# Low parts of eight mix units a layer: DVE subtraction replaced by an ACT negation and two adding transfers

## The chip, the cores and the metric

The kernel runs on one core of one Trainium2 chip. The metric is the device time of one execution in microseconds (us). The engines are named as in the profile: PE (TensorE, matmuls; PEld are its weight loads), DVE (VectorE), ACT (ScalarE), POOL (GpSimd), SP (SyncE, which here only issues transfers). SPq, ACTq and POOLq are the engines' own instruction queues, where transfers are issued.

## The reference

Two layers of a decoder trunk on x of 512 tokens by 1024 channels, all in float32. Each layer is a half-step SwiGLU FFN (1024 to 2816 and back), a token mixer, and a second half-step FFN; an RMS norm stands ahead of each. The mixer computes one wide projection of its normalised input and cuts it into branches:

```python
h = rms_norm(x, mix_norm[i])
z = h @ w_in[i]                      # columns: q, k, v | u_b, v_b | c | gates
y_a = dilated_attention_mixture(q, k, v)
y_b = spatial_gating(gelu(u_b), gelu(v_b), ...)    # layer norm of v_b, then a causal 128x128 mix
y_c = multiscale_pool(c, c_w[i], c_scale[i])       # trailing means over 2, 4, 8, 16 tokens
merged = sum of sigmoid(gates) * (y @ w_proj)
x = x + merged @ w_out[i]
```

## The kernel before

Activations lie transposed in SBUF (channels on partitions, 512 tokens in the free dimension). Every weight matrix is cut into **units** of 1024 rows by 256 columns, a tile of 128x2048 float32 (1 MB). A float32 product is made of three products in the format fp32r, which keeps fewer bits: with hi the rounded operand and lo = value - hi, it is w_hi*x_hi + w_hi*x_lo + w_lo*x_hi. A unit is thus 2 column halves x 8 row blocks x 3 = 48 matmuls of 128x512 (in the two VB units 96 of 128x256).

Each unit goes through a chain over two slots, s = 0 and 1, of the tiles raw, w_hi and w_lo:

- SP loads it into raw[s] (`load`, L370 to L382). It first waits for split_made of the unit that was in that slot.
- ACT rounds it: w_hi[s] <- raw[s] (`split` in the scalar block, L963 to L970). It waits for the load and for unit_done of the unit that used the slot two units before.
- DVE subtracts: w_lo[s] <- raw[s] - w_hi[s] (`split` in the vector block, L1418 to L1425), and signals split_made.
- PE waits for split_made (`unit`, L549) and runs the matmuls into PSUM; the last one signals unit_done. Before the first it waits until DVE or ACT has emptied the PSUM bank (`begin`).

There is no planner. The order on each engine is the order of its program, written out by hand, and semaphores tie the engines together. Each engine takes its instructions strictly in order.

The units of the mix stage are, in order, C0, C1 (pooling branch), UB0, UB1 (u_b), VB0, VB1 (v_b), V0, V1, V2 (values), and then the ones of queries and keys, gates and projections. Around them:

- The norm of the mixer's input is not applied to the input. PE sums squares behind C0 (`norm_sums`), DVE and ACT make rstd from it (`inverse_root`, L1518, and `root`, L1016), and each result is scaled by rstd as DVE takes it from PSUM.
- DVE's trailing sums for the four pooling groups (`pool_sums`, L1777) stand between the evacuation of C0, C1 and UB0; PE's pooling product (`pool_out`) follows UB0 and UB1.
- ACT's gelu of UB0 and UB1 (L1256) waits for DVE's evacuation, and ACT's steps for VB0 and VB1 stand behind the gelu of UB0 and of UB1. Its gelu of VB0 and VB1 reads PSUM directly (L1265).
- The layer norm of v_b follows VB1: statistics on DVE, a square root on ACT (L1276), ahead of ACT's step for V1; DVE normalises, splits V1, and scales.
- POOL builds the attention masks at the start of the program. In each layer it has one instruction, the causal mask of w_sT (L530), which needs ACT's copy at L1237.
- ACT issues five loads of parameters of 256 KB each (L1224 to L1230) at the start of the mix stage, ahead of its step for C1.

Of the kernel before, what the change touches and what calls it, by code (L numbers as in the profile page):

```python
# [18 lines left out]
F32 = mybir.dt.float32  # L19
# [6 lines left out]
P = 128  # L26
# [49 lines left out]
def trunk(nc, x, ffn1_norm, ffn1_w_gate, ffn1_w_up, ffn1_w_down, mix_norm, w_in, b_gate, b_ln_g,  # L76
# [46 lines left out]
    with ExitStack() as ctx:  # L123
# [176 lines left out]
        s_made = sem("s_made")  # L300
        s_hi_made = sem("s_hi_made")
        s_ready = sem("s_ready")

        block = ctx.enter_context(nc.Block())

# [3 lines left out]
        PHASE = 6 * 2 * 3 * KD  # L309
        SCORES_AT = (10, 48, 86, 124, 162, 194, 226, 258)  # L310
        TURNS_AT = (38, 76, 114, 152, 185, 217, 249, 281)
        MASK_STEPS = 1 + P // RES + (RES - 1) + 6 * RES


# [3 lines left out]

        SUMS_AT = D - P
        OUT_BANKS = (0, 2, 0, 1)  # L320

        def index7(n):

# [156 lines left out]
        @block.gpsimd  # L480
        def _(pool):
            def fill(t, c):
                nc.gpsimd.memset(t, c).then_inc(consts_made, 1)
            fill(ident[:, :], 0.0)
            fill(ones[:, :], 1.0)
            pool.wait_ge(consts_made, 2)
            nc.gpsimd.affine_select(out=ident[:, :], in_=ident[:, :], compare_op=ALU.not_equal, fill=1.0,
                                    base=0, pattern=[[-1, P]], channel_multiplier=1).then_inc(consts_made, 1)
            fill(masks[:, :], 0.0)
            pool.wait_ge(consts_made, 4)  # L490

            nc.gpsimd.memset(masks[:, NEAR + P:KEYS], MASKED).then_inc(mask_step, 1)
            n = 1
            for d in range(0, P, RES):
                m2 = masks[:, NEAR + P:KEYS]
                pool.wait_ge(mask_step, n)
                nc.gpsimd.affine_select(out=m2, in_=m2, compare_op=ALU.not_equal, fill=0.0, base=-d,
                                        pattern=[[-1, P]], channel_multiplier=1).then_inc(mask_step, 1)
                n += 1
            pool.wait_ge(mask_step, n)  # L500
            for r in range(1, RES):
                nc.gpsimd.tensor_copy(masks[:, r * KEYS + NEAR + P:(r + 1) * KEYS], masks[:, NEAR + P:KEYS]).then_inc(mask_step, 1)
                n += 1
            for r in range(RES):


                near = masks[:, r * KEYS + P:r * KEYS + NEAR]
                for sign, base_ in ((1, r - P), (-1, P + WINDOW0 - r)):
                    nc.gpsimd.affine_select(out=near, in_=near, compare_op=ALU.is_ge, fill=MASKED, base=base_,
                                            pattern=[[-sign, 2 * P]], channel_multiplier=RES * sign).then_inc(mask_step, 1)  # L510
                    n += 1
                    pool.wait_ge(mask_step, n)

                ends = masks[:, r * KEYS:r * KEYS + P]
                for sign, base_, fill_ in ((1, r, MASKED), (-1, WINDOW0 - r, MASKED), (-1, 3 * P - 1 - r, 0.0)):
                    nc.gpsimd.affine_select(out=ends, in_=ends, compare_op=ALU.is_ge, fill=fill_, base=base_,
                                            pattern=[[-sign, P]], channel_multiplier=RES * sign).then_inc(mask_step, 1)
                    n += 1
                    pool.wait_ge(mask_step, n)

                m1 = masks[:, r * KEYS + NEAR:r * KEYS + NEAR + P]
                nc.gpsimd.affine_select(out=m1, in_=m1, compare_op=ALU.is_ge, fill=MASKED, base=0,
                                        pattern=[[-1, P]], channel_multiplier=1).then_inc(mask_step, 1)
                n += 1
            assert n == MASK_STEPS
            for layer in range(DEPTH):

                pool.wait_ge(side_evacuated[1], 4 + layer * 4 + (2 * layer + 1) * (PART_PAIRS[2][1] - PART_PAIRS[1][0]))

                nc.gpsimd.affine_select(out=w_sT[:, :], in_=w_sT[:, :], compare_op=ALU.is_ge, fill=0.0, base=0,  # L530
                                        pattern=[[0, KB], [1, CHUNK]], channel_multiplier=-1).then_inc(w_sT_made, 1)

        @block.tensor
        def _(pe):
# [422 lines left out]
        def _(act):  # L957
# [2 lines left out]
                                            "pT_written", "head", "merged", "unit7", "l0", "l1", "l2", "t", "s")}  # L960
            slot = [0]

            def split(k=UNIT_K, n=UNIT_N, parts=1):  # L963

                s = slot[0]
                slot[0] = 1 - s
                act.wait_ge(raw_loaded[s], counts[f"raw{s}"].next(16 * parts))

                act.wait_ge(unit_done, counts["unit"].now(2))
                nc.scalar.activation(w_hi[s][:, 0:k * n], raw[s][:, 0:k * n], ACT.Copy).then_inc(hi_made, 1)  # L970

            def taken(s):
# [47 lines left out]
                    nc.scalar.activation(cols, cols, ACT.Sqrt)  # L1020
                nc.scalar.activation(rstd[:, :], rstd[:, :], ACT.Sqrt).then_inc(std_made, 1)

            def step(k=UNIT_K, n=UNIT_N, parts=1):

                split(k, n, parts)
                counts["unit"].next()

            widths = [k1 - k0 for k0, k1 in DOWN_K]
# [191 lines left out]
            for layer in range(DEPTH):  # L1220
# [9 lines left out]
                act.dma_start(ln_b[:, :], b_ln_b[bass.ds(layer, 1)].rearrange("a s -> (a s)").partition_broadcast(P)).then_inc(params_loaded, 16)  # L1230


                step()
                root(norm_cols)
                counts["ev0"].next()
                act.wait_ge(side_done[1], counts["sd1"].next())
                nc.scalar.activation(w_sT[:, :], side[1][:, 0:KB * P], ACT.Copy).then_inc(side_evacuated[1], 1)  # L1237

                step()
                counts["ev1"].next()  # L1240

                def pool_hi(s):
# [8 lines left out]
                    mm.then_inc(yc_hi_made, 1)  # L1251

                for u in range(2):
                    step()
                    act.wait_ge(evacuated[u], counts[f"ev{u}"].next())
                    nc.scalar.activation(pair(ub, u), pair(ub, u), ACT.Gelu).then_inc(gelu_made, 1)  # L1256
                    pool_hi(u)
# [1 line left out]

                act.wait_ge(rstd_made, 2 + layer * 3)  # L1260
                for u in range(2):
                    step()
                    act.wait_ge(unit_done, counts["unit"].now(2))
                    for t in range(TILES):
                        mm = nc.scalar.activation(vb[:, t * BW + u * UNIT_N:t * BW + (u + 1) * UNIT_N],  # L1265
                                                  psum[u][:, t * UNIT_N:(t + 1) * UNIT_N], ACT.Gelu,
                                                  scale=norm_cols[:, t:t + 1])
                    mm.then_inc(evacuated[u], 1)
                    counts[f"ev{u}"].next()
# [15 lines left out]

                for u in range(GROUPS):

                    step(parts=1 if u < GROUPS - 1 else 2)
                    counts[f"ev{u % 2}"].next()
                take_values(0)  # L1290
                counts["sd0"].next()
# [107 lines left out]

        @block.vector  # L1400
        def _(dve):
            counts = {k: Count() for k in ("unit", "hi", "step", "h_hi", "sq", "acc", "side0", "side1", "std", "rstd",
                                           "silu", "act_hi", "gelu", "ln_std", "yc_hi", "yb_hi", "exp",
                                           "head", "gate", "merged", "pooled", "y", "half", "scored_b", "unit7",
                                           "l0", "l1", "l2", "s_hi", "t", "acc_hi")}
# [12 lines left out]
            def split(k=UNIT_K, n=UNIT_N):  # L1418

                s = slot[0]  # L1420
                slot[0] = 1 - s
                dve.wait_ge(hi_made, counts["hi"].next())
                a = slice(0, k * n)
                nc.vector.tensor_tensor(w_lo[s][:, a], raw[s][:, a], w_hi[s][:, a].bitcast(F32),  # L1424
                                        ALU.subtract).then_inc(split_made, 1)  # L1425

            def step(k=UNIT_K, n=UNIT_N):

# [345 lines left out]
            for layer in range(DEPTH):  # L1774
# [27 lines left out]

                for u in range(2):
                    if u == 0:
                        split()
                        inverse_root(True)
                        for i in range(4):
                            nc.vector.memset(c_pad[:, i * CP:i * CP + PAD], 0.0)
                        for s in range(2):
                            nc.vector.memset(sums[s][:, 0:PAD], 0.0)  # L1810
                    done()
                    c2 = c_pad[:, 2 * u * CP:2 * (u + 1) * CP].rearrange("p (c s) -> p c s", s=CP)[:, :, PAD:CP]
                    v_ = evac(u, scaled(c2, u))
                    dve.wait_ge(evacuated[u], v_)

                    pool_sums(2 * u)
                    split()
                    pool_sums(2 * u + 1)

                for u in range(2):  # L1820
                    if u == 1:
                        split()
                    done()
                    evac(u, scaled(two(pair(ub, u)), u))
                    if u == 1:

                        counts["side1"].next()
                        counts["se1"].next()
                    yc_lo_part(u)
                    counts[f"side{u}"].next()  # L1830
                for u in range(2):
                    split()
                    counts["unit"].next()
                    counts[f"ev{u}"].next()

# [15 lines left out]
                                                 ln_mv[:, 2 * t:2 * t + 1], ln_rs[:, t:t + 1], ALU.subtract, ALU.mult)  # L1851
                chain(i_)

                split()
                vb4 = vb[:, :].rearrange("p (t c) -> p t c", c=BW)
                dve.wait_ge(params_loaded, 16 * 5 + layer * (16 * 5))
                chain(nc.vector.tensor_tensor(vb4, vb4, ln_g[:, :].unsqueeze(1).broadcast_to([P, TILES, BW]), ALU.mult))
# [31 lines left out]

                for u in range(GROUPS):  # L1890
                    if u > 0:
                        split()
                    if u == 2:
                        gating(0)
                        counts["side0"].next(2)
# [175 lines left out]
```

## Time and profile before

| | |
|---|---|
| Time, median of 2 runs | 2287.62 us (2287.34 to 2287.9) |
| Span of the profiled execution | 2285.9 us |
| PE busy | 2275.0 us (100%), 13549 matmuls |
| PEld busy | 1998.1 us (87%) |
| DVE busy | 1529.1 us (67%), 1721 instructions |
| ACT busy | 849.6 us (37%), 937 instructions |
| POOL busy | 30.8 us (1%), 70 instructions |
| Granted PE clock, mean | 0.999 |
| DMA | 222.68 MB, mean 97 GB/s |

The span runs from the first to the last instruction of the profiled execution; the time of a run also holds what lies around it. A busy PE is no more than a PE with a matmul in flight, since matmuls overlap. The first mix stage begins with the unit C0 at about 361 us, and the nine units from C0 to V2 end at about 468 us.

### The profile page before, as it was taken

Reading aid. Unit: us, or ns where it says so; the run is one execution under the profiler, and the core shown is the slowest. Engines: PE = TensorE matmul, PEld = TensorE weight load, DVE = VectorE, ACT = ScalarE, POOL = GpSimd, SP = SyncE. Lnnn points to the kernel's source line nnn. Section 1 sums busy time; section 2 is a strip of 40 time slices with the busy share of each in tenths; the row PEclk is TensorE's granted clock in tenths of the full one; section 3 lists DMA queues with packets and bytes.
Section 4 is the critical chain, followed back from the end, with each engine's and each line's share of the span. In section 5 each row is a group of like instructions: output and inputs, shape, how many; then the busy total and the mean of one; then the engine's idle time right before and its main releaser. Section 6 shows DMA issues by size and latency. Waiting matters only on the chain.

```text
span 2285.9 us, 31530 instructions
## 1 busy us (share of the span) xinstructions
PE 2275.0 (100%) x13549; PEld 1998.1 (87%) x13549; DVE 1529.1 (67%) x1721; ACT 849.6 (37%) x937; POOL 30.8 (1%) x70
## 2 busy tenths in 40 slices
PE   9999999999999999999999999999999999999998
PEld 7898998888888888989888989889888888899897
DVE  6895977455544568959668959665554355698694
ACT  5343433323522334424334434332244224344342
POOL 5000000000000000000000000000000000000000
PEclk9999999999999999999999999999999999999999
DMA  5324233322222423323223333332212333233232
GB/s 162 97 93 129 75 111 115 93 74 66 79 83 87 129 85 100 111 92 112 94 90 112 94 111 94 110 115 84 83 51 79 96 118 99 79 108 128 75 113 72
DMA packets 231393, 222.68 MB, mean 97 GB/s; under 512 B 4208, under 2 KB 229600, under 8 KB 231264
## 3 DMA queue, kind: packets, MB, share of 16 engines
q1 hardware_dynamic: 225744, 215.29, 30.0%
q10 hardware_dynamic: 5520, 5.51, 0.7%
q8 instruction: 100, 1.64, 0.3%
q14 instruction: 29, 0.24, 0.0%
HBM read 218.69 MB, written 2.10 MB: 97 GB/s over the span
## 4 chain that ended last, share of the span: by engine, by line
PE 99%; DVE 1%; ACT 0%; issue 0%; DVEq 0%; POOL 0%; POOLq 0%
PE psum L571 56%; PE psum L623 16%; PE side L623 12%; PE psum L837 6%; PE psum L771 2%; PE side L571 1%; PE psum L583 1%; PE side L894 1%; PE side L854 1%; PE side L874 0%; PE side L879 0%; PE side L781 0%; PE side L753 0%; PE side L862 0%; PE psum L698 0%; PE side L792 0%
## 5 line engine op out<-in xcount | busy, mean ns | idle before, releaser
L571 PE MATMUL psum<-h_hi,w_hi 128*128 128x512 f32 x944 | 369.5, 391 | 0.2 <-DVE wide L1446 0.2
L571 PE MATMUL psum<-h_hi,w_lo 128*128 128x512 f32 x944 | 367.4, 389 | 0.0
L571 PE MATMUL psum<-h_lo,w_hi 128*128 128x512 f32 x944 | 367.3, 389 | 0.0
L1424 DVE TENSOR_TENSOR w_lo<-raw,w_hi 128x2048 fp32r<-128x2048 f32 (+2 forms) x127 | 248.4, 1956 | 100.2 <-ACT w_hi L970 99.4
L970 ACT ACTIVATE w_hi<-raw 128x2048 fp32r<-128x2048 f32 (+2 forms) x127 | 208.6, 1642 | 246.9 <-PE psum L571 219.8
L623 PE MATMUL psum<-s_hi,hi 128*128 128x256 f32 x1024 | 289.8, 283 | 0.0
L623 PE MATMUL psum<-s_lo,hi 128*128 128x256 f32 x1024 | 289.8, 283 | 0.0
L571 PE MATMUL psum<-act_hi,w_lo 128*128 128x512 f32 x704 | 273.9, 389 | 0.0
L1068 ACT ACTIVATE hi<-t_sum 128x1536 fp32r<-128x1536 f32 (+1 forms) x128 | 134.2, 1055 | 264.7 <-DVE t_sum L1608 264.7
L571 PE MATMUL psum<-act_hi,w_hi 128*128 128x512 f32 x576 | 224.1, 389 | 0.0
L571 PE MATMUL psum<-act_lo,w_hi 128*128 128x512 f32 x576 | 224.1, 389 | 0.0
L623 PE MATMUL psum<-s_hi,t_lo 128*128 128x256 f32 x768 | 217.3, 283 | 0.0
L623 PE MATMUL side<-s_lo,hi 128*128 128x256 f32 x768 | 217.3, 283 | 0.0
L623 PE MATMUL side<-s_hi,hi 128*128 128x256 f32 x768 | 217.3, 283 | 0.0
L571 PEld LDWEIGHTS psum<-h_hi,w_hi 128*128 128x128 f32 x944 | 177.2, 188 | 37.8 <-issue 0.7
L571 PEld LDWEIGHTS psum<-h_lo,w_hi 128*128 128x128 f32 x944 | 177.2, 188 | 37.3 <-issue 0.7
L571 PEld LDWEIGHTS psum<-h_hi,w_lo 128*128 128x128 f32 x944 | 177.2, 188 | 36.8
L623 PEld LDWEIGHTS psum<-s_hi,hi 128*128 128x128 f32 x1024 | 196.6, 192 | 0.0
L623 PEld LDWEIGHTS psum<-s_lo,hi 128*128 128x128 f32 x1024 | 196.6, 192 | 0.0
L1489 DVE SCALAR_TENSOR_TENSOR xT<-psum,xT 128x1024 f32<-128x1024 f32 x53 | 64.9, 1224 | 139.6 <-PE psum L571 139.3
L571 PEld LDWEIGHTS psum<-act_hi,w_lo 128*128 128x128 f32 x704 | 132.1, 188 | 27.4
L623 PEld LDWEIGHTS side<-s_hi,hi 128*128 128x128 f32 x768 | 147.4, 192 | 0.3
(272 smaller groups left out, 4342.2 us busy)
## 6 DMA issues: line engine op xcount, KB each, us to landing
raw<-in_ffn_w_up_dram SPq DMA_DIRECT2D x44, 1024.0 KB, 5.4
raw<-in_ffn_w_gate_dram SPq DMA_DIRECT2D x43, 1024.0 KB, 5.4
raw<-in_w_in_dram SPq DMA_DIRECT2D x42, 1024.0 KB, 5.3
raw<-in_ffn_w_down_dram SPq DMA_DIRECT2D x32, 1024.0 KB, 5.2
raw<-in_ffn_w_down_dram SPq DMA_DIRECT2D x16, 768.0 KB, 4.5
raw<-in_w_in_dram SPq DMA_DIRECT2D x24, 512.0 KB, 4.2
raw<-in_w_out_dram SPq DMA_DIRECT2D x8, 1024.0 KB, 5.3
raw<-in_w_proj_b_dram SPq DMA_DIRECT2D x8, 512.0 KB, 3.5
```

Source lines behind the costliest of these rows:

```text
L571: mm = nc.tensor.matmul(dst[:, c * S:(c + 1) * S], l[:, a], r[:, b], start=first and k == ks[0] and n == 0, stop=last and k == ks[-1] and ...
L583: mm = nc.tensor.matmul(o, l[:, k * P:(k + 1) * P], r[:, k * S:(k + 1) * S], start=(k == 0 and n == 0), stop=(k == KD - 1 and n == 2))
L623: mm = nc.tensor.matmul(o[:, col:col + HALF], l(k), r[:, b], start=k == 0 and n == 0, stop=k == KH - 1 and n == 2)
L771: mm = nc.tensor.matmul(d, l[:, k * S + t * P:k * S + (t + 1) * P], r[:, b], start=(k == 0 and m == 0), stop=(k == KD - 1 and m == 2))
L837: mm = nc.tensor.matmul(psum[0][:, c * S:(c + 1) * S], l[:, k * UNIT_N + c * P:k * UNIT_N + (c + 1) * P], r[:, k * S:(k + 1) * S], start=( ...
L854: nc.tensor.matmul(outs[b][h * HQ:(h + 1) * HQ, col:col + k1 - k0], t[rows_of(b), q + h * HQ:q + (h + 1) * HQ], t[rows_of(b), k + k0:k + k ...
L894: mm = nc.tensor.matmul(side[1][rows_of(b), KEYS + q0:KEYS + q1], v[:, col:col + HEAD_DIM], pT[b][:, c0:c0 + q1 - q0], start=(m == 0), sto ...
L970: nc.scalar.activation(w_hi[s][:, 0:k * n], raw[s][:, 0:k * n], ACT.Copy).then_inc(hi_made, 1)
L1068: nc.scalar.activation(dst, src, ACT.Copy).then_inc(hi_made, 1)
L1424: nc.vector.tensor_tensor(w_lo[s][:, a], raw[s][:, a], w_hi[s][:, a].bitcast(F32), ALU.subtract).then_inc(split_made, 1)
L1489: i_ = nc.vector.scalar_tensor_tensor(x_, src, scale, x_, ALU.mult, ALU.add)
```

## The change

For eight units a layer, C1 to V2, the low part is made in another way. ACT first writes -raw, rounded to fp32r, into w_lo in two halves, each with its own signal, and then the high part as before. POOL waits for each half and issues a transfer of 512 KB from raw to that half of w_lo which adds what it brings to what is there, so that w_lo becomes raw - w_hi. DVE no longer subtracts. It waits for the high part and for both transfers and writes one column with a memset, which signals split_made. The mask of w_sT on POOL now stands behind the transfers of the first of the eight units.

```diff
+        negative_made = sem("negative_made")
+        lo_added = [[sem(f"lo_added{s}{h}") for h in range(2)] for s in range(2)]
...
+        ADDED = 8
+        ADDED_SLOT = (1, 1)
...
@@ gpsimd
             for layer in range(DEPTH):
 
+                def low_parts(i):
+                    j = layer * ADDED + i
+                    s = (first_slot(layer) + i) % 2
+                    for h in range(2):
+                        a = slice(h * UNIT_K * P, (h + 1) * UNIT_K * P)
+                        pool.wait_ge(negative_made, 2 * j + h + 1)
+                        pool.dma_start(w_lo[s][:, a].bitcast(F32), raw[s][:, a], accum_op=ALU.add).then_inc(lo_added[s][h], 16)
+
+                low_parts(0)
                 pool.wait_ge(side_evacuated[1], 4 + layer * 4 + (2 * layer + 1) * (PART_PAIRS[2][1] - PART_PAIRS[1][0]))
 
                 nc.gpsimd.affine_select(out=w_sT[:, :], in_=w_sT[:, :], compare_op=ALU.is_ge, fill=0.0, base=0,
                                         pattern=[[0, KB], [1, CHUNK]], channel_multiplier=-1).then_inc(w_sT_made, 1)
+                for i in range(1, ADDED):
+                    low_parts(i)
...
@@ scalar
-            def split(k=UNIT_K, n=UNIT_N, parts=1):
+            def split(k=UNIT_K, n=UNIT_N, parts=1, added=False):
 
                 s = slot[0]
                 slot[0] = 1 - s
                 act.wait_ge(raw_loaded[s], counts[f"raw{s}"].next(16 * parts))
 
                 act.wait_ge(unit_done, counts["unit"].now(2))
+                if added:
+                    for h in range(2):
+                        a = slice(h * UNIT_K * P, (h + 1) * UNIT_K * P)
+                        nc.scalar.activation(w_lo[s][:, a], raw[s][:, a], ACT.Copy, scale=-1.0).then_inc(negative_made, 1)
                 nc.scalar.activation(w_hi[s][:, 0:k * n], raw[s][:, 0:k * n], ACT.Copy).then_inc(hi_made, 1)
...
@@ vector
+            def split_added():
+
+                s = slot[0]
+                slot[0] = 1 - s
+                dve.wait_ge(hi_made, counts["hi"].next())
+                n_ = counts[f"added{s}"].next(16)
+                for h in range(2):
+                    dve.wait_ge(lo_added[s][h], n_)
+                mark = 109 + counts["mark"].next()
+                nc.vector.memset(small[:, mark:mark + 1], 0.0).then_inc(split_made, 1)
...
-                step()
+                assert slot[0] == ADDED_SLOT[layer]
+                step(added=True)
...
-                        split()
+                        split_added()
```

In the mix stage the eight calls of `step` in the scalar block, from C1 to V2, become `step(added=True)`, and the eight calls of `split` for the same units in the vector block become `split_added()`, each in its old place. In both blocks the calls of the other units stay as they are.

## Rows read from the trace of the kernel before

**Rows 1.** First line of the page: the span of the profiled execution.

```profile
span 2285.9 us, 31530 instructions
```

**Rows 2.** Waits of PE over the whole span: who waited, for whom, us, times, longest.

```profile
...
PE psum L698 <- POOL ident L487: 1.7, 1, 1.7
PE side L598 <- DVE acc L1769: 1.3, 1, 1.3
```

**Rows 3.** Timeline of ACT, 345 to 480 us: start, us, line, operation, [idle before, releaser].

```profile
...
367.74 1.92 ACT L970 ACTIVATE w_hi<-raw 128x2048 fp32r<-128x2048 f32 x1 [1.93 <-issue]
...
375.34 1.91 ACT L970 ACTIVATE w_hi<-raw 128x2048 fp32r<-128x2048 f32 x1
384.91 1.92 ACT L970 ACTIVATE w_hi<-raw 128x2048 fp32r<-128x2048 f32 x1 [7.67 <-PE psum L571]
...
400.10 1.92 ACT L970 ACTIVATE w_hi<-raw 128x2048 fp32r<-128x2048 f32 x1
...
411.75 1.91 ACT L970 ACTIVATE w_hi<-raw 128x2048 fp32r<-128x2048 f32 x1
...
423.05 1.93 ACT L970 ACTIVATE w_hi<-raw 128x2048 fp32r<-128x2048 f32 x1
...
438.03 1.91 ACT L970 ACTIVATE w_hi<-raw 128x2048 fp32r<-128x2048 f32 x1
...
461.64 1.06 ACT L1272 ACTIVATE yb_hi<-wide 128x1024 fp32r<-128x1024 f32 x1 [3.04 <-DVE wide L1872]
```

**Rows 4.** Timeline of PE, first matmul of C1, UB0, UB1, VB0, VB1, V0, V1.

```profile
373.65 0.47 PE L571 MATMUL psum<-h_hi,w_hi 128*128 128x512 f32 x1
...
384.65 0.39 PE L571 MATMUL psum<-h_hi,w_hi 128*128 128x512 f32 x1
...
396.85 0.79 PE L571 MATMUL psum<-h_hi,w_hi 128*128 128x512 f32 x1
...
409.50 0.68 PE L771 MATMUL psum<-w_hi,h_hi 128*128 128x256 f32 x1
...
421.40 0.28 PE L771 MATMUL psum<-w_hi,h_hi 128*128 128x256 f32 x1
...
432.92 0.40 PE L571 MATMUL psum<-h_hi,w_hi 128*128 128x512 f32 x1
...
443.83 0.39 PE L571 MATMUL psum<-h_hi,w_hi 128*128 128x512 f32 x1
```

**Rows 5.** Timeline of DVE, 345 to 480 us.

```profile
...
373.43 0.16 DVE L1522 TENSOR_SCALAR small<-side 128x4 f32<-128x4 f32 x1 [1.45 <-PE side L609]
...
381.54 2.29 DVE L1424 TENSOR_TENSOR w_lo<-raw,w_hi 128x2048 fp32r<-128x2048 f32 x1
...
392.83 0.69 DVE L1784 TENSOR_TENSOR sums<-c_pad 128x512 f32<-128x512 f32 x1
...
408.38 1.23 DVE L1446 TENSOR_TENSOR ub<-psum,rstd 128x1024 f32<-128x1024 f32 x1 [4.04 <-PE psum L571]
```

**Rows 6.** Issues of DMA on the page, part 6: KB each, median us to landing.

```profile
...
raw<-in_w_in_dram SPq DMA_DIRECT2D x42, 1024.0 KB, 5.3
...
raw<-in_w_in_dram SPq DMA_DIRECT2D x24, 512.0 KB, 4.2
```

**Rows 7.** DMA in 365 to 373 us: queue of ACT, packets, MB, share.

```profile
...
q10 hardware_dynamic: 1488, 1.31, 49.0%
```

**Rows 8.** Timeline of PE: its last matmuls, start and us.

```profile
...
2277.60 0.60 PE L939 MATMUL psum<-ident,xT 128*128 128x128 f32 x4
```

**Rows 9.** Stretches at the end: us, busy PE, PEld, DVE, ACT, POOL, PEclk, DMA share, GB/s.

```profile
...
2279.00:2280.50 1.50, 0.00 (x0) 0.00 (x0) 1.50 (x3) 0.99 (x2) 0.00 (x0) 1.00 0.65 242
2281.00:2283.00 2.00, 0.00 (x0) 0.00 (x0) 0.21 (x1) 0.00 (x0) 0.00 (x0) 0.50 1.04 394
```

**Rows 10.** Timeline of PE, 1.5 to 10 us: the transposes ahead of the first unit.

```profile
...
1.74 3.25 PE L698 MATMUL psum<-ident 128*128 128x128 f32 x14 [1.74 <-POOL ident L487]
...
9.13 0.93 PE L698 MATMUL psum<-ident 128*128 128x128 f32 x7
```

More of the change, by code:

```diff
@@ L320, in trunk, with first_slot @@
         OUT_BANKS = (0, 2, 0, 1)
+        def first_slot(layer):
+            return ADDED_SLOT[layer]
         def index7(n):
@@ L1021, in root, with step @@
                 nc.scalar.activation(rstd[:, :], rstd[:, :], ACT.Sqrt).then_inc(std_made, 1)
-            def step(k=UNIT_K, n=UNIT_N, parts=1):
-                split(k, n, parts)
+            def step(k=UNIT_K, n=UNIT_N, parts=1, added=False):
+                split(k, n, parts, added)
                 counts["unit"].next()
@@ L1237, in _ @@
                 nc.scalar.activation(w_sT[:, :], side[1][:, 0:KB * P], ACT.Copy).then_inc(side_evacuated[1], 1)
-                step()
+                step(added=True)
                 counts["ev1"].next()
@@ L1253, in _ @@
                 for u in range(2):
-                    step()
+                    step(added=True)
                     act.wait_ge(evacuated[u], counts[f"ev{u}"].next())
@@ L1261, in _ @@
                 for u in range(2):
-                    step()
+                    step(added=True)
                     act.wait_ge(unit_done, counts["unit"].now(2))
@@ L1286, in _ @@
                 for u in range(GROUPS):
-                    step(parts=1 if u < GROUPS - 1 else 2)
+                    step(parts=1 if u < GROUPS - 1 else 2, added=u < GROUPS - 1)
                     counts[f"ev{u % 2}"].next()
@@ L1401, in _ @@
         def _(dve):
-            counts = {k: Count() for k in ("unit", "hi", "step", "h_hi", "sq", "acc", "side0", "side1", "std", "rstd",
+            counts = {k: Count() for k in ("unit", "hi", "mark", "added0", "added1", "step", "h_hi", "sq", "acc", "side0", "side1", "std", "rstd",
                                            "silu", "act_hi", "gelu", "ln_std", "yc_hi", "yb_hi", "exp",
@@ L1816, in _ @@
                     pool_sums(2 * u)
-                    split()
+                    split_added()
                     pool_sums(2 * u + 1)
@@ L1821, in _ @@
                     if u == 1:
-                        split()
+                        split_added()
                     done()
@@ L1831, in _ @@
                 for u in range(2):
-                    split()
+                    split_added()
                     counts["unit"].next()
@@ L1852, in _ @@
                 chain(i_)
-                split()
+                split_added()
                 vb4 = vb[:, :].rearrange("p (t c) -> p t c", c=BW)
@@ L1891, in _ @@
                     if u > 0:
-                        split()
+                        split_added() if u == 1 else split()
                     if u == 2:
```

## The prediction

> **What bounds the kernel now.** I read the page first and then the waits of TensorE (PE). In a span of 2285.9 us [rows 1] PE waited for others in only two places worth a microsecond, 1.7 and 1.3 us, both at the start of the program [rows 2]. So the time is the length of the stream of matmuls. Nothing that VectorE (DVE) or ScalarE (ACT) no longer does can shorten it, and an edit elsewhere is paid only where it makes PE wait. The third view was the timeline of ACT, DVE and PE over the first mix stage, to see how long before its first matmul each weight unit starts to be converted. I call the distance from the start of ACT's conversion to the unit's first matmul its lead. By [rows 3] and [rows 4]:
> - C1: 373.65 - 367.74 = 5.91 us. UB0: 384.65 - 375.34 = 9.31. UB1: 396.85 - 384.91 = 11.94. VB0: 409.50 - 400.10 = 9.40.
> - VB1: 421.40 - 411.75 = 9.65. V0: 432.92 - 423.05 = 9.87. V1: 443.83 - 438.03 = 5.80. V2 is converted when V0 has ended (443.83), and PE needs it a whole unit of V1 later, 10.9 us (443.83 - 432.92 is such a unit) and some transposes.
>
> C1 and V1 are short for different reasons. ACT comes to C1 only behind the last residual of the FFN, and to V1 only behind the square root of the layer norm.
>
> **What is removed.** Sixteen DVE subtractions of 2.29 us, eight a layer [rows 5]. Worth 0 us on the path, since PE waited for none of them. Memsets of one column take their place, 0 us as well.
>
> **What is added on ACT.** Two negated copies of 128x1024 a unit. The nearest row is a copy of that shape from SBUF to fp32r, 1.06 us [rows 3]. They stand ahead of the unit's high part, so the high part comes about 2 us later, but it now ends before the low part does and sets nothing. ACT has idle time before most conversions ([rows 3] shows 7.67 us before UB1's), so the 2 us hit no other unit; for C1 they push the root by 2 us, which in any case waits for DVE, below.
>
> **What is added on POOL and the DMA engines.** After each negated half POOL issues a transfer of 512 KB that adds raw onto it. No row shows a transfer issued by POOL, one from SBUF to SBUF, or one that adds. I bound T, the time from the end of the first negated half to the landing of the second transfer, for the pair together moves 1 MB. A plain load of 1 MB takes 5.3 us from issue to landing and one of 512 KB 4.2 [rows 6]. With the DMA engines full, they moved 394 GB/s [rows 9], so 1.05 MB takes 2.7 us of the 5.3, and 2.6 are fixed. Low end: the pair costs as one plain load, T = 5.3. High end: three passes (read raw, read the target, write), 2.6 + 3 x 2.7 = 10.6. I take two passes, because reads of both operands have to come in before the write and the write can run beside them, as the write of a plain load does: T = 2.6 + 2 x 2.7 = 8.0. The issue of the second half 1 us after the first lies inside this. A unit then needs 1.06 + T = **9.1 us** of lead (6.4 at the low end, 11.7 at the high end).
>
> On the price of such a transfer the Trainium skill says, in "DMA: Bandwidth & Descriptors", section on the anatomy of a GpSimd-issued DMA, that one costs about 2.0 us plus bytes over 436 GB/s, and in "Collectives: The Full Stack", Part 3, that an adding transfer reads two sources and so runs at half the rate. No run here shows either; together they would make T an estimated 6.8, and the sum below about 15 us where I get 29.
>
> **The waits that come with it.** DVE now waits for both landings in split_added, and its program is in order. Behind it stand, after C1, the inverse root and all that needs rstd; after UB1, the last pooling sums and the evacuation of UB0; after VB0, the evacuation of UB1. SP's loads wait for split_made too. At worst such a load starts with its neighbour unit, and 5.3 us fit into a unit of 10.9, so they are hidden (5.6 us spare), but they now run beside the transfers and share the engines. POOL itself has only the mask of w_sT in its queue, between C1's and UB0's transfers: 0 us, since PE needs w_sT far later, with V1.
>
> **Unit by unit, for T = 8.0.**
> - C1: 9.1 - 5.9 = 3.2. ACT's own five loads, 1.31 MB issued from 365 us on [rows 7], are worth 3.3 us of full engines and partly still run. I add 1.5: **4.7**.
> - UB0: DVE starts the inverse root when C1's low part has landed, thus with C1's first matmul. Before, from that DVE operation (373.43, [rows 5]) to UB0's conversion it was 1.9 us, so the lead is 11.0 - 1.9 = 9.1. UB1's load is issued at the same moment and overlaps by 2.3 us: I add 1.5 of need. Stall **1.5**.
> - UB1: need 9.1 + 2 for VB0's load beside it, lead 11.9: **0**. Landing 11.1 us after C1's end.
> - VB0: from the end of UB1's low part to VB0's conversion it was 400.10 - 392.83 = 7.3 us (pooling sums, evacuation, gelu, yc). So the conversion starts 18.4 us after C1's end, and PE comes to VB0 at 1.5 + 11.9 + 12.7 = 26.1. Lead 7.7: stall **1.4**.
> - VB1: DVE is free when VB0 starts; from UB1's evacuation to VB1's conversion it was 411.75 - 408.38 = 3.4 us, lead 11.9 - 3.4 = 8.5, need 9.1 + 0.4: stall **0.9**.
> - V0: lead 9.9 + 0.9, need 9.1 + 1.5: 0. V2: 0. V1: 9.1 - 5.8 = **3.3**, nothing runs beside it.
>
> Sum 11.8 a layer, 23.6 for two.
>
> The clock comes on top. After its last matmuls (to 2278.20, [rows 8]) PE was idle, and the granted clock was still 1.00 in 2279 to 2280.5 and 0.50, that is 1.2 for 2.4 GHz, from 2281 on [rows 9]. So it fell in a pause of PE that had begun some 2.5 us before. The pauses ahead of C1 and V1 would be longer. What such a fall costs no row shows directly. The nearest: the first 14 transposes of the program took 3.25 us and 7 of the same form later 0.93 [rows 10], so 14 should take 1.86: 1.4 us lost at a start from rest. Four stalls make 5.6 us. Ends: nothing, and 1.4 for every stall above zero (14 us). "TensorE: Matmul & The Clock Gate" (Trainium skill, Part 1) says the same in kind, that an idle array is put back to half rate; the rows decide the size here.
>
> Total 23.6 + 5.6 = 29 us: 2315 us against the profiled span of 2285.9. The median of the runs shown, 2287.6, lies 1.7 us above that span, and I carry this over: **2317 us**, 1.3% slower. A change under 2%, 45.8 us, counts here as none, which is about what a measurement can tell.
>
> **Rivals.**
> 1. Everything is hidden. If T is at its low end of 5.3 or below, only C1 (0.5 to 2) and V1 (0.6) stall: 2 to 5 us, 2290 to 2293. For it: the loads' 5.3 us. Against: an addition must read its target as well. Chance 0.12.
> 2. Slow transfers make the POOL path the bound of the mix stage (the other side). Place: the chain negated half, transfer, PE. At T = 10.6 the stalls are C1 7.3, UB0 4.1, UB1 0, VB0 4.0, VB1 3.5, V1 5.9, thus 24.8 a layer and 49.5 in all, with 14 for the clock 63.5: 2351 us, 2.8% slower. At T = 14, with every transfer slower still, about 2385. The line of 2% is crossed at T of about 9.3. For it: nothing in the trace bounds the start of a POOL transfer, and loads share the engines. Against: two passes account for an addition, and each chain but C1's and V1's starts early in a unit. Chance 0.38.
> 3. It gets faster because DVE does less in a stage where it is busy. PE waits for DVE nowhere in this stage [rows 2], so only a matmul stream that ran faster beside a quieter DVE could do that. Nothing shows such a thing; its gain would be under 2 us. Chance of over 2% faster 0.01.
> That the low parts are not computed by the transfers at all is excluded by the code, since DVE waits for both.
>
> **How the numbers follow.** Forecast (a slowdown of 5 to 45 us, T between 5.8 and 9.3) 0.49, rival 1 0.12, rival 2 0.38, faster 0.01. Range 2292 to 2365: the lower end cuts off most of rival 1, the upper end lies above T = 10.6 and leaves out about one in ten. Within 2%: 0.49 + 0.12 = 0.61. Slower 0.38. Faster 0.01.
>
> **What would show it.** In the profile after, PE's waits for the memset of split_added should appear at the first matmul of C1 and of V1 in both layers, 3 to 5 us each, and shorter ones at UB0, VB0 and VB1; UB1, V0 and V2 should have none. The pair of transfers should land 8 us after the first negated half. The granted clock should fall to 0.50 behind the long waits only. DVE should be 30 to 37 us less busy, at no gain. I am wrong if T is not 8 (then all stalls move together), if PE waits at UB1 or V0, or if a wait stands in PE's evacuations instead of its weights.

## The result and the profile after

The changed kernel takes 2312.85 us (2312.33 to 2313.37, 2 runs) against 2287.62: ratio 1.0111, 95% interval 1.0081 to 1.014. It is slower by 25.2 us: under 2%, and clear of the noise. The forecast was 2317, with a range of 2292 to 2365. The profiled execution spans 2310.6 us, 24.7 more than [rows 1].

From the page: the span, the busy times that changed, the queues and the issues.

```profile
span 2310.6 us, 31610 instructions
...
PE 2281.6 (99%) x13549; PEld 2001.3 (87%) x13549; DVE 1493.5 (65%) x1721; ACT 879.7 (38%) x969; POOL 58.5 (3%) x102
...
q0 software_dynamic: 4608, 16.78, 3.9%
...
PE 93%; DMA 3%; DVE 2%; ACT 1%; issue 1%; POOL 0%; ACTq 0%; DVEq 0%; POOLq 0%
...
w_lo<-raw POOLq DMA_DIRECT2D x32, 512.0 KB, 6.2
```

DVE is 36 us less busy and ACT 30 us more. The chain that ended last, 99% PE before, now runs for 3% of its length through the new transfers. Next, the waits of PE (who, for whom, us, times, longest), against [rows 2]:

```profile
PE psum L590 <- DVE small L1460: 14.2, 4, 4.0
PE psum L790 <- DVE small L1460: 4.0, 3, 1.5
PE psum L717 <- POOL ident L495: 1.7, 1, 1.7
PE side L617 <- DVE acc L1804: 1.0, 1, 1.0
```

L1460 is the memset of split_added. The four waits of L590 are C1 and V1 of both layers; the three of L790 are VB0 and VB1 in layer 1 and VB1 in layer 2. VB0 of layer 2 has none, and UB0, UB1, V0 and V2 do not appear. PE's timeline shows the seven: C1, VB0, VB1 and V1 of layer 1, then C1, VB1 and V1 of layer 2:

```profile
377.31 0.47 PE L590 MATMUL psum<-h_hi,w_hi 128*128 128x512 f32 x1 [3.75 <-DVE small L1460]
...
416.33 0.36 PE L790 MATMUL psum<-w_hi,h_hi 128*128 128x256 f32 x1 [0.99 <-DVE small L1460]
...
429.51 0.35 PE L790 MATMUL psum<-w_hi,h_hi 128*128 128x256 f32 x1 [1.44 <-DVE small L1460]
...
455.17 0.47 PE L590 MATMUL psum<-h_hi,w_hi 128*128 128x512 f32 x1 [3.00 <-DVE small L1460]
...
1520.65 0.77 PE L590 MATMUL psum<-h_hi,w_hi 128*128 128x512 f32 x1 [4.02 <-DVE small L1460]
...
1572.05 0.36 PE L790 MATMUL psum<-w_hi,h_hi 128*128 128x256 f32 x1 [1.53 <-DVE small L1460]
...
1598.09 0.47 PE L590 MATMUL psum<-h_hi,w_hi 128*128 128x512 f32 x1 [3.38 <-DVE small L1460]
```

The chain of waits around C1 shows what such a wait is made of (start, us, what): half a negation, POOL's issue, the transfers, then the unit's 48 matmuls.

```profile
367.41 1.07 ACT w_lo L992
368.48 0.30 issue
368.78 0.94 POOL w_lo L542
369.72 7.23 DMA w_lo<-raw
377.18 0.14 issue
377.31 12.79 PE psum L590 x48
```

The 12.79 us at the end are too long for 48 matmuls; the clock is why. Stretches by engine (busy PE, PEld, DVE, ACT, POOL, then PEclk, DMA share, GB/s):

```profile
378.00:381.00 3.00, 3.00 (x9) 2.33 (x8) 2.34 (x2) 3.00 (x6) 1.28 (x2) 0.50 0.83 265
382.00:390.00 8.00, 8.00 (x37) 6.60 (x36) 5.24 (x18) 0.81 (x1) 0.16 (x1) 1.00 0.77 148
```

In 378 to 381 us the granted clock is 0.50 (1.2 GHz) and 9 matmuls lie in the stretch, where 15 lie in it in the kernel that keeps PE busy (below); from 382 us it is 1.00 again. The transfers' landings can be read from DVE's memsets, which end its waits:

```profile
377.11 0.06 DVE L1460 MEMSET small<- 128x1 f32 x1 [10.37 <-DMA w_lo<-raw]
...
387.67 0.06 DVE L1460 MEMSET small<- 128x1 f32 x1 [2.49 <-DMA w_lo<-raw]
...
400.20 0.06 DVE L1460 MEMSET small<- 128x1 f32 x1 [5.60 <-DMA w_lo<-raw]
...
416.12 0.06 DVE L1460 MEMSET small<- 128x1 f32 x1 [7.10 <-DMA w_lo<-raw]
...
429.31 0.06 DVE L1460 MEMSET small<- 128x1 f32 x1 [8.27 <-DMA w_lo<-raw]
...
439.88 0.06 DVE L1460 MEMSET small<- 128x1 f32 x1 [10.51 <-DMA w_lo<-raw]
...
454.96 0.06 DVE L1460 MEMSET small<- 128x1 f32 x1 [6.50 <-DMA w_lo<-raw]
...
462.24 0.06 DVE L1460 MEMSET small<- 128x1 f32 x1 [1.52 <-DMA w_lo<-raw]
```

ACT began the negations of these units at 367.41, 379.01, 390.19, 407.47, 419.49, 429.56, 446.21 and 452.26. With 1.05 us for the first half, T comes out as 8.6 (C1), 7.6 (UB0), 9.0 (UB1), 7.6 (VB0), 8.8 (VB1), 9.3 (V0), 7.7 (V1) and 8.9 us (V2). In layer 2 it is 8.9, 7.6, 7.6, 7.6, 9.0, 9.1, 8.1 and 9.0 in the same order.

**Why T is not the same everywhere.** Looking at what else the DMA engines carried between the end of the first half and the landing gives a pattern. With nothing beside it a pair takes 7.6 us (VB0 in both layers). Beside a whole weight load of 1.04 MB it takes 9.1 to 9.3 (V0), and beside ACT's own loads 8.6 and 8.9 (C1). But VB1 takes 8.8 and 9.0 with only 0.1 MB of weight load beside it; what it has is one load of instructions of about 0.02 MB (queue q8). The kernel in which copies take the place of the additions (below) shows this with no other load beside: its pairs take 4.8 us, but at VB1 of layer 1 6.6. There, from 416.53 to 423.09 us, the GB/s in 40 slices and the instruction queue are:

```profile
GB/s 0 0 0 0 0 0 0 0 250 400 425 425 400 400 400 375 100 375 375 400 475 400 375 400 300 50 0 0 25 0 25 25 25 25 25 25 0 0 0 0
...
q8 instruction: 1, 0.02, 0.9%
```

Nearly all bytes are through after two thirds of the time, and a thin rest arrives late. This is a coincidence seen in several units and not isolated; in layer 2 of the copying kernel VB1 has such a load too, and takes 4.8.

**Where the 24.7 us are.** The listed waits for the memset are 18.2 us. Behind them the four units C1, V1, C1, V1 took 12.79, 12.78, 13.14 and 11.14 us. A unit behind a wait but at full clock takes 11.2 (shown by the kernel with the filling transposes, below), so the low clock cost 1.6 + 1.6 + 1.9 + 0 = 5.1 us. That is counted to the end of the last matmul. Without a wait the next unit's first matmul starts earlier than that, 11.0 us behind the unit's own first one ([rows 4], 373.65 to 384.65), because a matmul that lasts 0.39 us overlaps the next. Each of the seven waits thus also loses this overlap of about 0.2, some 1.2 to 1.4 us together. 18.2 + 5.1 + 1.4 = 24.7, with the last term rounded the way that closes the sum.

### The profile page after: what moved, and what is told of

It is laid out like the page before. It is cut to its first block, busy times and chain, and to the rows that moved or that the text cites. A ratio compares the mean times of both kernels' runs of the same rounds, so it can differ in the third digit from the quotient of the medians.

```text
span 2310.6 us, 31610 instructions
## 1 busy us (share of the span) xinstructions
PE 2281.6 (99%) x13549; PEld 2001.3 (87%) x13549; DVE 1493.5 (65%) x1721; ACT 879.7 (38%) x969; POOL 58.5 (3%) x102
## 4 chain that ended last, share of the span: by engine, by line
PE 93%; DMA 3%; DVE 2%; ACT 1%; issue 1%; POOL 0%; ACTq 0%; DVEq 0%; POOLq 0%
PE psum L590 52%; PE psum L642 16%; PE side L642 12%; PE psum L856 6%; DMA w_lo<-raw 3%; PE psum L790 1%; PE side L590 1%; PE psum L602 1%; PE side L913 1%; PE side L873 1%; ACT w_lo L992 0%; POOL w_lo L542 0%; PE side L898 0%; PE side L893 0%; PE side L800 0%
## 5 line engine op out<-in xcount | busy, mean ns | idle before, releaser
L590 PE MATMUL psum<-h_hi,w_hi 128*128 128x512 f32 x944 | 372.0, 394 | 14.4 <-DVE small L1460 14.2
L590 PE MATMUL psum<-h_lo,w_hi 128*128 128x512 f32 x944 | 369.3, 391 | 0.0
L590 PE MATMUL psum<-h_hi,w_lo 128*128 128x512 f32 x944 | 369.3, 391 | 0.0
L590 PE MATMUL psum<-act_hi,w_lo 128*128 128x512 f32 x704 | 273.9, 389 | 0.0
L1448 DVE TENSOR_TENSOR w_lo<-raw,w_hi 128x2048 fp32r<-128x2048 f32 (+2 forms) x111 | 211.6, 1907 | 74.8 <-ACT w_hi L993 73.8
L590 PEld LDWEIGHTS psum<-h_hi,w_hi 128*128 128x128 f32 x944 | 178.3, 189 | 53.4 <-issue 16.1
L590 PE MATMUL psum<-act_hi,w_hi 128*128 128x512 f32 x576 | 224.1, 389 | 0.0
L590 PE MATMUL psum<-act_lo,w_hi 128*128 128x512 f32 x576 | 224.1, 389 | 0.0
L590 PEld LDWEIGHTS psum<-h_lo,w_hi 128*128 128x128 f32 x944 | 178.7, 189 | 37.5 <-issue 0.7
L590 PEld LDWEIGHTS psum<-h_hi,w_lo 128*128 128x128 f32 x944 | 178.4, 189 | 37.6
L590 PEld LDWEIGHTS psum<-act_hi,w_lo 128*128 128x128 f32 x704 | 132.1, 188 | 27.5
L642 PEld LDWEIGHTS side<-s_lo,hi 128*128 128x128 f32 x768 | 147.4, 192 | 0.3
```

The lines of the kernel that those rows point to most:

```text
L590: mm = nc.tensor.matmul(dst[:, c * S:(c + 1) * S], l[:, a], r[:, b], start=first and k == ks[0] and n == 0, stop=last and k == ks[-1] and ...
L642: mm = nc.tensor.matmul(o[:, col:col + HALF], l(k), r[:, b], start=k == 0 and n == 0, stop=k == KH - 1 and n == 2)
```

## The experiments

All times are ratios to the kernel before, run on the same chip. Its median there was 2287.47 (the first four experiments) and 2287.43 (the last four). Theory A: PE waits at a unit for what its lead lacks, and loses clock behind long waits.

**Six units (C1 and V1 by subtraction), and the complement.**

```diff
+        ON = (1, 2, 3, 4, 5, 7)          # the complement: ON = (0, 6)
...
+                    if i not in ON:
+                        return            # POOL: no transfers for this unit
...
-                step(added=True)
+                step(added=0 in ON)       # ACT, and so for the other units
...
+                if i not in ON:
+                    return split()        # DVE: the subtraction
```

> C1 and V1 are split by DVE's subtraction again, the other six units of each layer keep the transfers (24 of 32 transfers). Theory A, late landings at the units with a short lead: the four waits of PE at C1 and V1 (14.2 us together) and the low clock behind them (6.8 us) go, the 4.0 us at VB0 and VB1 stay, so 3 to 6 us over the kernel before, about 2292. Theory B, every transfer costs alike wherever it stands (by slowing matmuls or queues): three quarters of the 25 us stay, about 2306.

> The complement: only C1 and V1 get their low parts by transfers (8 of 32 transfers). Theory A: their waits of 3 to 4 us each and the low clock behind them stay, 14 to 21 us over the kernel before, 2302 to 2309. Theory B: a quarter of 25 us, about 2294.

Measured: with six units 2294.97 us (2292.47 to 2295.38), ratio 1.0031 (1.0019 to 1.0042); with C1 and V1 alone 2308.76, ratio 1.0095 (1.0078 to 1.0111). The waits of PE, first of the kernel with six units, then of the one with C1 and V1:

```profile
PE psum L793 <- DVE small L1469: 4.4, 4, 1.6
```

```profile
PE psum L593 <- DVE small L1469: 13.8, 4, 3.8
```

Three quarters of the transfers cost 7.5 us and one quarter costs 21.3 (theory A wanted 14 to 21), where a price for each transfer alike wanted 19 and 6. Theory B is out. But the 3 to 6 us that theory A gave the kernel with six units was missed. Its profiled execution spans 2290.9, 5.0 over [rows 1], which its 4.4 us of waits and the lost overlap explain, and its clock never fell there. The three shortest of its seven runs (2292.47 to 2293.36) have a mean clock of 0.999, as the profiled one has; the four longest (2294.97 to 2295.38) have 0.998. So in these four some 2 us more went to the low clock, although no wait in the profile is longer than 1.6 us; behind which wait, no profile shows.

**DVE's wait for UB1 later.**

```diff
                     pool_sums(2 * u)
-                    split_added()
+                    if u == 0:
+                        split_added()
                     pool_sums(2 * u + 1)
+                    if u == 1:
+                        split_added()
```

> All eight units with transfers, but DVE waits for UB1's landing behind the last pooling sums instead of ahead of them. Theory A, the waits at VB0 and VB1 come from DVE's work queued behind UB1's landing, which makes ACT begin VB0 late: these 4.0 us go, the ones at C1 and V1 stay, about 21 us over the kernel before. Rival C, the transfers of VB0 and VB1 are themselves too slow for their units: no change from the changed kernel, 25 us over.

Measured: 2311.56 us, ratio 1.0104 (1.0087 to 1.0121). The sum I expected, 21, was missed: it is 24.1. The waits of PE:

```profile
PE psum L590 <- DVE small L1460: 13.5, 4, 4.1
...
PE psum L790 <- DVE small L1460: 1.3, 2, 0.8
```

The waits at the VB units did fall, from 4.0 to 1.3 us. ACT began VB0's negation at 405.32 instead of 407.47, and VB0's pair landed at 413.97 instead of 416.12: the same 8.65 us later. VB0 no longer waits. So the wait at VB0 came from DVE's work queued behind UB1's landing, and not from a slower transfer. Layer 2 of the changed kernel agrees: there UB1's pair landed sooner (T 7.6 against 9.0), and VB0 had no wait. In the profiled execution the low clock took the gain back: it spans 2310.7 us at a mean clock of 0.994, the changed kernel 2310.6 at 0.996. The chain (start, us, what) has the units behind the four long waits, C1 with UB0 and V1 in both layers:

```profile
377.20 24.72 PE psum L590 x96
...
454.29 12.76 PE psum L590 x48
```

```profile
1519.90 23.45 PE psum L590 x96
...
1595.36 13.99 PE psum L590 x48
```

At full clock 96 matmuls behind a wait take 22.2 us and 48 take 11.2, so the low clock costs 2.6 + 1.6 + 1.3 + 2.8 = 8.3 us here and 5.1 in the changed kernel: 3.2 us more, against 3.4 us of waits less. All four runs of this kernel show a mean clock of 0.994 or 0.995, and both of the changed kernel 0.996, so it is no accident of one execution. Why the clock stayed down longer is open; I read the waits from this run and not the total.

**PE kept busy ahead of C1 and V1.**

```diff
+            def fill(o, n):
+                for _ in range(n):
+                    nc.tensor.transpose(o[:, 0:P], ident[:, :], ident[:, :])
...
                 o = begin(1)
+                fill(o, 24)               # C1; 20 for V1
                 columns(o, unit(), h_hi, h_lo, range(KD), True, True).then_inc(unit_done, 1)
```

> The changed kernel with 24 small transposes on PE just ahead of its wait for C1 and 20 ahead of its wait for V1, written to PSUM that the unit overwrites; by the 0.13 us of such a transpose they last 3.1 and 2.6 us and fit into waits of 3.9 and 2.9. Theory A, the low clock follows from PE's pause: the granted clock stays at 1.00, and 5 to 7 of the 25 us come back, 18 to 20 over the kernel before. Rival D, the low clock has another cause, or costs nothing: no change, or slower by the transposes.

Measured: 2306.96 us, ratio 1.0085 (1.0068 to 1.0102): 19.5 us over, 6 less than the changed kernel and inside the 18 to 20 of theory A. PE around C1 (timeline), a stretch (columns as above), and the chain's entry for the unit:

```profile
372.97 2.78 PE L722 MATMUL psum<-ident 128*128 128x128 f32 x24
377.13 0.50 PE L590 MATMUL psum<-h_hi,w_hi 128*128 128x512 f32 x1 [1.38 <-DVE small L1469]
```

```profile
378.00:381.00 3.00, 3.00 (x15) 2.46 (x14) 2.42 (x2) 3.00 (x6) 1.36 (x2) 1.00 0.92 270
```

```profile
377.13 11.21 PE psum L590 x48
```

C1's first matmul starts 0.18 us sooner than in the changed kernel (377.13 against 377.31), yet the clock stays at 1.00 and the unit takes 11.21 us instead of 12.79. V1 and both units of layer 2 take 11.19 to 11.22 as well. The waits left are:

```profile
PE psum L590 <- DVE small L1469: 5.8, 5, 1.8
PE psum L796 <- DVE small L1469: 2.9, 4, 1.5
```

With the 10.3 us that the transposes last, PE is held up for 19.0 us, no less than the 18.2 before; only the clock differs. The low clock follows from the pause and costs 5 to 6 us. The fifth wait of the first row, 0.3 us, is UB0 in layer 2, where T was 8.5.

**A copy in place of the addition.**

```diff
-                        pool.dma_start(w_lo[s][:, a].bitcast(F32), raw[s][:, a], accum_op=ALU.add).then_inc(lo_added[s][h], 16)
+                        pool.dma_start(w_lo[s][:, a].bitcast(F32), raw[s][:, a]).then_inc(lo_added[s][h], 16)
```

> The two POOL transfers of each unit copy raw instead of adding it, so w_lo holds raw and the product is another one; everything else is as in the changed kernel. Theory E, two passes: from the end of the first negated half to the landing of the second transfer the pair needs one pass of 2.7 us less than the 7.6 to 9.3 us of the changed kernel, 5 to 6.5 us; the waits at C1 and V1 fall below 1.5 us each, the clock stays up, 2 to 8 us over the kernel before. Rival F, the price lies in POOL's issue and in the latency of its queue: the landing stays where it is, 20 to 25 us over.

Measured: 2293.78 us (2291.42 to 2296.02), ratio 1.0027 (1.0017 to 1.0037): 6.3 over, inside the 2 to 8 of theory E. The transfers' queue (packets, MB, share of the 16 engines), PE's waits, and the landings of C1 and V1:

```profile
q0 software_dynamic: 4608, 16.78, 1.8%
```

```profile
PE psum L590 <- DVE small L1460: 3.8, 3, 2.1
```

```profile
375.75 0.06 DVE L1460 MEMSET small<- 128x1 f32 x1 [8.89 <-DMA w_lo<-raw]
...
447.62 0.06 DVE L1460 MEMSET small<- 128x1 f32 x1 [3.60 <-DMA w_lo<-raw]
```

At V1, where nothing ran beside, the negation began at 441.76 and T is 4.8 us against 7.7. The queue's share times the span over 32 transfers is 1.8% x 2293.7 / 32 = 1.3 us of all engines for a copy and 3.9% x 2310.6 / 32 = 2.8 for an addition. An addition costs the engines two passes, and the 2.9 us between the two T at V1 are near the 2.7 that the prediction gave to one. POOL's issue is in both. It is shorter for a copy (0.53 us against 0.86), which makes up some 0.4 of the 2.9, so rival F is out as the main price. At C1 (negation begun at 367.53) T fell less, from 8.6 to 7.2. There PE still waited 2.15 us, more than the 1.5 expected, and behind C1 the granted clock did fall to 0.50 in both layers, in layer 2 at a wait of only 1.16 us.

**One transfer of 1 MB.**

```diff
-                    for h in range(2):
-                        a = slice(h * UNIT_K * P, (h + 1) * UNIT_K * P)
-                        pool.wait_ge(negative_made, 2 * j + h + 1)
-                        pool.dma_start(w_lo[s][:, a].bitcast(F32), raw[s][:, a], accum_op=ALU.add).then_inc(lo_added[s][h], 16)
+                    pool.wait_ge(negative_made, 2 * j + 2)
+                    pool.dma_start(w_lo[s][:, :].bitcast(F32), raw[s][:, :], accum_op=ALU.add).then_inc(lo_added[s][0], 16)
...
-                for h in range(2):
-                    dve.wait_ge(lo_added[s][h], n_)
+                dve.wait_ge(lo_added[s][0], n_)
```

> One adding transfer of 1 MB a unit, issued when both halves are negated, in place of two of 512 KB. Theory E: the engines' work for the 1 MB is the same and starts 1 us later, while one issue of POOL goes; landing 8 to 9.5 us after the first negated half, waits equal or up to 1 us longer at C1 and V1, 25 to 32 us over the kernel before. Rival F, the price is per transfer: one issue and one latency less, landing at 5 to 7 us, under 15 us over.

Measured: 2318.85 us, ratio 1.0138 (1.0122 to 1.0154): 31.4 over. PE's waits:

```profile
PE psum L588 <- DVE small L1457: 14.8, 4, 4.0
PE psum L788 <- DVE small L1457: 6.6, 4, 2.6
```

V1's negation began at 447.39 and its memset stands at 456.75, so the landing comes 8.3 us after the first half, 0.6 later than with two transfers. Theory E's landing (8 to 9.5) and time are met, and rival F's 5 to 7 us are not. The halves are worth about 6 us of the kernel: 3.2 us of waits, as the first one starts 1 us sooner, and about 3 at the low clock, which here also came behind VB1 of layer 2 (a wait of 2.57 us).

**V1 converted ahead of the layer norm's root.**

```diff
-                act.wait_ge(ln_var_made, counts["ln"].next())
-                nc.scalar.activation(ln_rs, ln_rs, ACT.Sqrt).then_inc(ln_std_made, 1)
...
                     step(parts=1 if u < GROUPS - 1 else 2, added=u < GROUPS - 1)
+                    if u == 0:
+                        act.wait_ge(ln_var_made, counts["ln"].next())
+                        nc.scalar.activation(ln_rs, ln_rs, ACT.Sqrt).then_inc(ln_std_made, 1)
```

> All eight units with transfers; ACT converts V1 ahead of the square root of the layer norm instead of behind it. V1's lead grows from 5.8 to about 9.3 us, its transfers are unchanged. Theory A, a unit waits for what its lead lacks: V1 waits 0 to 0.5 us instead of 3, and 6 to 10 us come back (two waits of 3 us and their low clock), 15 to 19 us over the kernel before. Rival: the square root, 3 to 4 us later, delays DVE's normalisation and the wait moves there, no gain.

Measured: 2302.78 us, ratio 1.007 (1.0054 to 1.0085): 15.4 over, inside the 15 to 19 of theory A. PE's waits, and ACT around V1:

```profile
PE psum L590 <- DVE small L1461: 6.6, 2, 3.7
PE psum L790 <- DVE small L1461: 4.1, 3, 1.6
```

```profile
441.74 2.02 ACT L992 ACTIVATE w_lo<-raw 128x1024 fp32r<-128x1024 f32 x2
```

The two waits at V1 are gone and only C1's two are left in the first row. V1's transfers are the same; only its lead changed. The root, which ACT now reaches at 446.88, made nobody on PE wait.

**The version that the theory points to**: C1 by subtraction, seven units by transfers, and both moves above.

```diff
+        ON = (1, 2, 3, 4, 5, 6, 7)        # with the two edits of order shown above
```

> The version that theory A points to: C1 by subtraction, the other seven units by transfers, DVE's wait for UB1 behind the last pooling sums, V1 converted ahead of the layer norm's square root. PE should wait under 1.5 us in the two mix stages together: 0 to 2 us over the kernel before, although DVE is some 30 us less busy. The rival that a less busy DVE makes the kernel faster expects it 3 us or more below the kernel before.

Measured: 2288.81 us, ratio 1.0006 (0.9997 to 1.0015). The interval holds 1; but all eleven runs (2288.37 to 2289.16) lie above all of the kernel before (2286.9 to 2288.1), so if anything it is 1.4 us slower, and not faster. The span and the busy times from the page, and PE's wait for the memset:

```profile
span 2287.0 us, 31598 instructions
...
PE 2275.3 (99%) x13549; PEld 1997.9 (87%) x13549; DVE 1498.2 (66%) x1721; ACT 875.9 (38%) x965; POOL 54.7 (2%) x98
```

```profile
PE psum L793 <- DVE small L1470: 0.9, 2, 0.5
```

DVE is 31 us less busy than before, and nothing is gained. With the waits nearly gone, the kernel is back near PE's own length, and no version found beats the kernel before.

## Why the prediction was right, step by step

- **PE's stream is the bound, so a gain is not to be had.** Right. The kernel with seven transferred units, 31 us of DVE work less and 0.9 us of waits, ends at 1.0006.
- **The price of the pair, T = 8.0 us by two passes.** Right. It measured 7.6 to 9.3, and 7.6 at VB0 with nothing beside it. The copy shows the passes apart: 1.3 against 2.8 us of all engines a transfer. The estimate from the two pages of the Trainium skill, 6.8, was low by 0.8 at VB0. The Trainium skill's rule that an adding transfer reads two sources and so runs at half the rate ("Collectives: The Full Stack", Part 3) agrees with the doubled share of the queue.
- **C1 4.7 us.** Measured 3.75 and 4.02. The lead of 5.9 held. T was 8.6 and 8.9 there, where I had 8.0 and 1.5 for ACT's own loads; against the 7.6 of a pair alone these loads are worth 1.0 to 1.3.
- **UB0 1.5 us.** Wrong: there was none. I added 1.5 us for UB1's load beside the transfers, and T was 7.6 at UB0 in spite of it. Luck helped as well: in layer 1 C1 took 1.6 us longer at the low clock, which made UB0's lead 10.9 us where I had 9.1. At full clock, in the kernel with the filling transposes, UB0 of layer 2 did wait, 0.3 us. A load beside is no fixed surcharge; how much it costs depends on how far it overlaps, and VB1 shows that a weight load is not the only cause of a long T.
- **UB1, V0, V2 none.** Right.
- **VB0 1.4, VB1 0.9 us, by DVE's work behind a landing.** Right in layer 1, and the other way round in size (0.99 and 1.44). In layer 2 VB0 had none and VB1 1.53. The later wait for UB1 showed the mechanism: 4.0 us fell to 1.3, and VB0's part to nothing.
- **V1 3.3 us, for want of lead.** Measured 3.4 in layer 2 and 3.00 in layer 1. With its conversion moved ahead of the root, it is gone.
- **The clock, 5.6 us from four stalls of 1.4.** Measured 5.1, in three of the four: 1.6, 1.6, 1.9 and 0. The filling transposes gave it back, so the cause is shown; that the size came so near is partly luck. With nearly the same four waits the kernel with the later wait for UB1 lost 8.3, and the copying kernel lost clock behind a wait of 1.16 us, where I expected that behind the long waits only. "TensorE: Matmul & The Clock Gate" (Trainium skill, Part 1) says that an idle array is put back to half rate; the trace agrees with 0.50 around three of the four waits, and around the fourth, of 3.38 us, it shows no fall.
- **The sum.** 23.6 of waits against 18.2 and 1.4 of lost overlap, and 5.6 against 5.1: 29 against 24.7. The difference is UB0 (3.0), C1 (1.6), the VB units (0.6), the clock (0.5) and V1 (0.2), less the 1.4 for lost overlap that I had not counted.

Of the rivals, the hidden transfers failed by the need of an addition for two passes; with copies the kernel came near that rival's time (2293.78 against 2290 to 2293). The slow transfers failed by T, which nowhere passed 9.3 us in the changed kernel. Both were matters of one number that no row of before held, so the choice of two passes carried the forecast. That a less busy DVE makes the kernel faster failed in the kernel with seven units.

## What to carry to other kernels

Where the bounding engine already runs without waits, work taken from another engine is worth nothing, and the only question is whether the new path fits into each consumer's lead: list the leads first, and look for the shortest two. Count in the lead what an in-order engine does behind its new wait, and price an addition by transfer at two passes of the DMA engines, and leave a margin, since other loads lengthened it here by up to 1.7 us. Where a wait can't be avoided, its length isn't all it costs: a wait of PE of 3 to 4 us cost between nothing and 2.8 us more at the lower clock.

## What the runs showed of the hardware

- Behind nearly equal waits the clock differed. After 3.75 us of waiting at C1 the low stretch cost 1.6 us, after 4.02 it cost 1.9, and after the 3.38 of V1 in layer 2 nothing (the unit took 11.14 us). In the copying kernel the clock stood at 0.50 behind a wait of 1.16 us, and in the profile of the kernel with six units it stayed at 1.00 behind one of 1.63.
- POOL's issue of an adding transfer of 512 KB took 0.86 us (median), and 0.85 for one of 1 MB. For a plain copy of 512 KB it took 0.53.
- A copy from SBUF to SBUF issued by POOL took 3.4 us (median) from issue to landing, less than a load of 512 KB from DRAM by SP (4.2, [rows 6]); the addition took 6.2, and one of 1 MB 7.0.
- A pair of adding transfers with nothing beside it took 7.6 us, as said above, and 1.2 to 1.7 us more beside a whole weight load or, as it seems, beside one load of instructions of 0.02 MB.
